# A recurrent head's state and outputs one pipeline step later, the state ahead of the centring, and two groups of weight loads moved

### What does this kernel compute?

```python
xn = rms_norm(x, norm_w[l, 0])
u = xn @ w_in[l]          # retention q/k/v/gate, HGRN2 q/f_fwd/f_bwd/i/gate, Fourier channels, three branch gates
...
log_f, k = hgrn2_gate(z, lb)               # f = lb + (1-lb) sigmoid(z), k = 1 - f, per direction
b = jnp.cumsum(gc, axis=2)                 # decays within a chunk
...
state = (state * jnp.exp(b_last)[:, :, 0, :, None]
         + jnp.einsum('bhsd,bhse->bhde', kc * jnp.exp(b_last - b), vc))
...
ho = _rms(ho_f + ho_b) * hgrn_norm_w[l]
y_hgrn = (ho * jax.nn.silu(hg)) @ w_hgrn_o[l]
mix = (g_ret * y_ret + g_hgrn * y_hgrn + g_fft * y_fft) @ w_out[l]
```

### What was edited?

The pipeline has 20 steps. The state of head h moves to even step 2h + 4 and its outputs to odd step 2h + 5. VectorE does the state before the centring of the same step. The inverse roots (the exponent of h_rstd) and the final product of head h - 1 stand in the step of state h, the roots between the two exponents of ScalarE. In output steps without values, q and the gate projection stand one slot earlier between the outputs. Four branch gates instead of two fill the last two steps, two of them with weights in the merge's buffers, and the merge computes four instead of six. In the first layer the q, k and gate weights of retention's first head are loaded after x tiles 9 and 13 are normed. The Fourier branch's first gate weights get a buffer that is free before its last transform.

```diff
@@ -270,10 +271,10 @@
     f_wfn = tile("f_wfn", fa, [8, D], BF16)
     m = Map(POOL_B)
     f_mb = m("f_mb", [8, S], BF16)
-    f_wga = Ring([m("f_wga%d" % i, [8, 128], BF16) for i in range(2)], [sem("f_wga_in%d" % i) for i in range(2)])
+    f_wga = Ring([tile("f_wga0", fcg, [8, 128], BF16), m("f_wga1", [8, 128], BF16)], [sem("f_wga_in%d" % i) for i in range(2)])
...
@@ -429,10 +430,14 @@
             if h > 0:
                 e.wait_ge(*pe.after("v", l, h - 1, 7))
             e.dma_start(out=r_wv, in_=wcols(dwin[l], C_RV + h * 512, 512)).then_inc(*wv_in.load())
+            if l == 0 and h == 0:
+                e.wait_ge(*dve.after("xn", 0, 0, 9))
             e.dma_start(out=r_wq, in_=wcols(dwin[l], C_RQ + h * 256, 256)).then_inc(*wqk_in.load())
             e.dma_start(out=r_wk, in_=wcols(dwin[l], C_RK + h * 256, 256)).then_inc(wqk_in.sems[0], 16)
             if h > 0:
                 e.wait_ge(*pe.after("g", l, h - 1, 3, 3))
+            elif l == 0:
+                e.wait_ge(*dve.after("xn", 0, 0, 13))
             e.dma_start(out=r_wg[0], in_=wcols(dwin[l], C_RG + h * 512, 256)).then_inc(*wg_in.load())
             e.dma_start(out=r_wg[1], in_=wcols(dwin[l], C_RG + h * 512 + 256, 256)).then_inc(wg_in.sems[0], 16)
             if h > 0:
...
 
-    NSTEP = 19
+    NSTEP = 20
 
     GROUPS = (1, 2, 0, 3)
-    MERGE = (2, 3, 4, 5, 6, 7, 0, 1)
+    MERGE = (3, 5, 6, 7, 0, 1, 2, 4)
+    FIRST = (0, 1, 2, 4)
 
...
             u += [("v", vg, 2 * vh + 1)] if v else []
             u += [("gt", i - 2)] if 2 <= i < 18 else []
-            u += [("mg", i - 16, k) for k in range(2)] if i == 16 else []
-        return u + [("mg", 1, k) for k in range(2)]
+            u += [("mg", 2 * (i - 18) + n, k) for n in range(2) for k in range(2)] if i >= 18 else []
+        return u
 
     hunits = h_units()
...
                 e.wait_ge(*pe.after("v_", l, 3, 3))
                 e.dma_start(out=h_wv, in_=wcols(dwin[l], C_GA + 1024, 256)).then_inc(*hwv_in.load())
-            if i >= 3 and i % 2 == 1:
-                h = (i - 3) // 2
+            if i == 18:
+                e.wait_ge(*dve.after("hk", l, 15))
+                for n in range(2):
+                    e.dma_start(out=h_mw.tile(14 * l + n), in_=wcols(dwin[l], C_GA + 1024 + FIRST[2 + n] * 128, 128)).then_inc(*h_mw.load())
+            if i >= 4 and i % 2 == 0:
+                h = (i - 4) // 2
                 e.wait_ge(*act.after("mu", l, h))
                 for m in range(1, 16):
                     for d in range(2):
...
-        e.wait_ge(*dve.after("hk", l, 15))
         for p in range(8):
             c = MERGE[p]
-            for i in (0, 1) if p < 6 else (1,):
-                if p >= 2:
-                    e.wait_ge(*pe.after("hga", l, p - 2, 3))
+            for i in (0, 1) if p < 4 else (1,):
+                if p == 1:
+                    e.wait_ge(*pe.after("mg", l, 3, 1))
+                elif p >= 2:
+                    e.wait_ge(*pe.after("hga", l, (0, 1, 2, 2, 3, 3)[p - 2], 3))
                 if i == 0:
...
 
         def project(kind, i):
+            last = i + 2 * (kind == "gt") - 18
+            if last >= 0:
+                branch_gate(2 * last + (kind in ("q", "gt")), int(kind in ("zb", "gt")))
+                return
             h, s = i // 2, i % 2
...
-            if i >= 17:
-                branch_gate(i - 17, 0)
-                branch_gate(i - 17, 1)
-            if i % 2 == 1:
-                h = (i - 3) // 2
+            if i % 2 == 0:
+                h = (i - 4) // 2
                 project("zf", i)
                 project("zb", i)
                 if h >= 0:
@@ -967,8 +982,9 @@
                     for n in range(8, 15):
                         update(h, n)
             else:
-                h = (i - 4) // 2
+                h = (i - 5) // 2
                 c = h >= 0
+                v = i % 4 == 1
                 project("zf", i)
                 if c:
                     scores(h, 0)
@@ -976,18 +992,26 @@
                 if c:
                     outputs(h, 0)
                     scores(h, 1)
-                values(i, 0)
+                if v:
+                    values(i, 0)
+                else:
+                    project("q", i)
                 if c:
                     outputs(h, 1)
                     scores(h, 2)
-                project("q", i)
+                if v:
+                    project("q", i)
+                else:
+                    project("gt", i - 2)
                 if c:
                     outputs(h, 2)
                     scores(h, 3)
-                values(i, 1)
+                if v:
+                    values(i, 1)
                 if c:
                     outputs(h, 3)
-                project("gt", i - 2)
+                if v:
+                    project("gt", i - 2)
                 if c:
                     squares(h, 0)
                     squares(h, 1)
...
@@ -1066,7 +1090,11 @@
                     e.wait_ge(*r_st.landed(32 * l + 28 + n))
             e.activation(out=h_sq[:, GROUPS[j], :], in_=ps[6 + j % 2], func=AF.Square)._wait_ge(*pe.after("o", l, h, j)).then_inc(*act.step("hsq", l, h, j))
 
-        def exponents(i, h):
+        def inverse(h):
+            for k in range(2):
+                e.activation(out=h_rstd[:, k, :], in_=h_rstd[:, k, :], func=AF.Exp, scale=-0.5)._wait_ge(*act.after("rln", l, h, k)).then_inc(*act.step("rst", l, h, k))
+
+        def exponents(i, h, prev):
             p = i - 1
             if 0 <= p < 16:
                 for d in range(2):
@@ -1085,8 +1113,8 @@
                     if h > 0:
                         e.wait_ge(*dve.after("fin", l, h - 1, k))
                     e.activation(out=h_rstd[:, k, :], in_=pt[:, (4 + 2 * k) * 512:(6 + 2 * k) * 512], func=AF.Ln, scale=1.0 / 128, bias=epsb)._wait_ge(*pe.after("hss", l, h, k)).then_inc(*act.step("rln", l, h, k))
-                for k in range(2):
-                    e.activation(out=h_rstd[:, k, :], in_=h_rstd[:, k, :], func=AF.Exp, scale=-0.5)._wait_ge(*act.after("rln", l, h, k)).then_inc(*act.step("rst", l, h, k))
+            if prev is not None:
+                inverse(prev)
             if 0 <= p < 16:
                 for d in range(2):
                     e.wait_ge(*act.after("ep", l, p, d))
...
@@ -1253,18 +1293,20 @@
         for i in range(NSTEP):
             p = i - 1
             more = 0 <= p < 16
-            if i % 2 == 1:
-                h = (i - 3) // 2
+            if i % 2 == 0:
+                h = (i - 4) // 2
                 if more:
                     sums(p, 0)
                     sums(p, 1)
-                    centre(p)
                 if h >= 0:
                     state(h)
                 if more:
+                    centre(p)
                     decayed(p)
+                if h >= 1:
+                    finish(h - 1)
             else:
-                h = (i - 4) // 2
+                h = (i - 5) // 2
                 c = h >= 0
                 if c:
                     select(h, 0)
@@ -1284,8 +1326,7 @@
                     gated(h, 3)
                 if more:
                     decayed(p)
-                if c:
-                    finish(h)
+        finish(7)
         for p in range(8):
             c = MERGE[p]
             for g in range(NG):
...
@@ -1321,9 +1362,10 @@
         e.dma_start(out=f_row, in_=dfrow[:, :]).then_inc(*ftab_in.load())
         e.wait_ge(*pe.after("fz", l, 3, 3))
         e.dma_start(out=f_wfn, in_=dwfn[l].rearrange("(c p) n -> p c n", p=128)).then_inc(*wfn_in.load())
-        e.wait_ge(*pe.after("fp", l, 7))
         for c in range(8):
-            if c >= 2:
+            if c == 1:
+                e.wait_ge(*pe.after("fp", l, 7))
+            elif c >= 2:
                 e.wait_ge(*pe.after("fga", l, c - 2, 3))
             e.dma_start(out=f_wga.tile(8 * l + c), in_=wcols(dwin[l], C_GA + 2048 + c * 128, 128)).then_inc(*f_wga.load())
             if c == 1:
```

More of the change, by code:

```diff
@@ L257, in program @@
     f_row = m("f_row", [520], BF16)
+    fcg = m.off
     f_cg = m("f_cg", [2, 2, 256], BF16)
@@ L272, in program @@
     f_mb = m("f_mb", [8, S], BF16)
-    f_wga = Ring([m("f_wga%d" % i, [8, 128], BF16) for i in range(2)], [sem("f_wga_in%d" % i) for i in range(2)])
+    f_wga = Ring([tile("f_wga0", fcg, [8, 128], BF16), m("f_wga1", [8, 128], BF16)], [sem("f_wga_in%d" % i) for i in range(2)])
     mwo = m.off
     f_sg = [tile("f_sg%d" % i, fq + 2048 * i, [512], F32) for i in range(2)]
-    assert mwo + 16384 <= fa
+    assert mwo + 16384 <= fcg
     m = Map(MRG_B)
@@ L821, in hgrn_pool @@
                     src = dwho[l].rearrange("(h p) n -> p h n", p=128)[:, :, c * 128:(c + 1) * 128]
-                e.dma_start(out=h_mw.tile(14 * l + (2 * p + i if p < 6 else 6 + p)), in_=src).then_inc(*h_mw.load())
+                e.dma_start(out=h_mw.tile(14 * l + (2 + 2 * p + i if p < 4 else 6 + p)), in_=src).then_inc(*h_mw.load())
             if p >= 2:
@@ L936, in squares, with branch_gate @@
```

(70 more changed lines are left out.)

### Where does the old version spend its time?

One profiled execution on the slowest core, in us unless ns is written; L12 is line 12 of the kernel. 1 busy time (PEld: TensorE's weight loads), 2 busy tenths in 40 slices (PEclk: granted clock), 3 DMA queues, 4 the chain that ended last, 5 costly groups with the idle time before them and its releaser, 6 DMA issues.

```text
span 4361.5 us, 55005 instructions; the slowest of 8 cores (4343.5 to 4361.5 us)
## 1 busy us (share of the span) xinstructions
PE 3943.3 (90%) x21168; PEld 1934.4 (44%) x21168; DVE 2418.6 (55%) x3033; ACT 1845.3 (42%) x2365; POOL 583.4 (13%) x846
## 2 busy tenths in 40 slices
PE   4999999887869899999979999998887698999999
PEld 2444444454544444444434444444555444444444
DVE  4555541276664547898444555314667545379962
ACT  4332331466662215555323332315666613165541
POOL 0000001134322000111000000011243310001100
PEclk9999999988879999999989999999898899999999
DMA  5212115522108335554332211272221263265542
GB/s 132 36 20 28 25 21 88 64 25 35 28 20 139 60 41 174 59 58 75 107 65 37 33 24 23 33 102 34 35 25 25 68 109 47 37 185 56 57 85 102
DMA packets 385696, 263.57 MB, mean 60 GB/s; under 512 B 277152, under 2 KB 334880, under 8 KB 385184
## 3 DMA queue, kind: packets, MB, share of 16 engines
q0 software_dynamic: 339360, 125.33, 26.0%
q1 hardware_dynamic: 46080, 134.72, 9.5%
HBM read 327.64 MB, written 57.67 MB: 88 GB/s over the span
## 4 chain that ended last, share of the span: by engine, by line
PE 75%; DVE 9%; ACT 8%; issue 5%; DMA 2%; POOL 1%; ACTq 0%; DVEq 0%; SPq 0%; POOLq 0%
PE pt L1666 14%; PE pt L1682 7%; PE pt L534 5%; PE pt L455 5%; PE pt L579 5%; PE pt L853 4%; PE pt L461 3%; PE pt L867 3%; PE pt L1405 3%; PE pt L1408 3%; PE pt L574 3%; PE pt L553 3%; PE pt L1343 3%; PE pt L1016 2%; PE pt L1005 2%
## 5 line engine op out<-in xcount | busy, mean ns | idle before, releaser
L1666 PE MATMUL pt<-xnT,u_w 128*128 128x512 bf16 x2816 | 610.9, 380 | 3.4 <-ACT xnT L1577 3.4
L853 PE MATMUL pt<-xnT,h_w 128*128 128x512 bf16 x2048 | 469.6, 385 | 0.0
L1666 PEld LDWEIGHTS pt<-xnT,u_w 128*128 128x128 bf16 x2816 | 275.9, 98 | 336.9 <-issue 7.0
L1705 ACT ACTIVATE u_hc<-pt,prm 128x512 f32<-128x512 f32 x352 | 273.4, 779 | 252.2 <-PE pt L1666 252.1
L811 POOL TENSOR_SCALAR h_R<-h_T,h_mh 128x128 bf16<-128x128 f32 x480 | 279.9, 596 | 333.0 <-DVE h_T L1216 327.6
L853 PEld LDWEIGHTS pt<-xnT,h_w 128*128 128x128 bf16 x2048 | 199.9, 100 | 231.7 <-issue 14.2
L1682 PE MATMUL pt<-u_wdn,u_actT 128*128 128x512 bf16 x1344 | 295.3, 379 | 0.0
L455 PE MATMUL pt<-r_wv,xnT 128*128 128x512 bf16 x1024 | 237.5, 389 | 38.6 <-DMA r_wv<-w_in 16.1
L1722 DVE SCALAR_TENSOR_TENSOR u_hc<-pt,prm,u_hc 128x1023 f32<-128x1023 f32 (+1 forms) x176 | 225.8, 1283 | 53.1 <-ACT u_hc L1705 39.5
L534 PE MATMUL pt<-xnT,r_wg 128*128 128x512 bf16 x1024 | 227.5, 379 | 9.7 <-ACT r_V L593 9.7
L579 PE MATMUL pt<-r_roT,r_wro 128*128 128x512 bf16 x1024 | 231.5, 379 | 0.0
(11 more groups left out here) (257 smaller groups left out, 6975.5 us busy)
## 6 DMA issues: line engine op xcount, KB each, us to landing
u_w<-w_up POOLq DMA_DIRECT2D x88, 256.0 KB, 5.0
mret<-r_stg SPq DMA_DIRECT2D x64, 256.0 KB, 3.0
h_w<-w_in POOLq DMA_DIRECT2D x64, 256.0 KB, 6.5
h_mr<-mret SPq DMA_DIRECT2D x64, 256.0 KB, 5.7
xs<-o_yb SPq DMA_DIRECT2D x32, 512.0 KB, 3.5
d_xb<-xs SPq DMA_DIRECT2D x32, 512.0 KB, 3.9
u_wdn<-w_down POOLq DMA_DIRECT2D x44, 256.0 KB, 5.9
r_wv<-w_in POOLq DMA_DIRECT2D x8, 1024.0 KB, 12.1
```

The source lines that it names most:

```text
L853: r = e.matmul(ps[b + j], lhsT=h_w.tile(w)[:, k, :], rhs=xnT[:, k, g * 512:(g + 1) * 512], start=k == 0, stop=k == 7)
L1666: r = e.matmul(ps[i * 4 + g], lhsT=w[:, k, :], rhs=xnT[:, k, g * 512:(g + 1) * 512], start=k == 0, stop=k == 7)
L1705: e.activation(out=hc[i][:, g * 512:(g + 1) * 512], in_=ps[i * 4 + g], func=AF.Identity, scale=cw, bias=cb)._wait_ge(*pe.after("up", l, f, ...
```

### How long did it take before?

| | before |
|---|---|
| time, median of 3 (us) | 4384.61 (4382.99 to 4480.61) |
| the profiled execution's own time (us) | 4363.07 |
| span of its slowest core (us) | 4361.5 |
| TensorE busy | 3943.3 us, 90% |
| VectorE busy | 2418.6 us, 55% |
| ScalarE busy | 1845.3 us, 42% |
| GpSimd busy | 583.4 us, 13% |
| mean granted TensorE clock, this core | 0.961 |
| chain of waits, by engine | PE 75%, DVE 9%, ACT 8%, issue 5%, DMA 2%, POOL 1% |

### What was predicted before the run?

The prediction took ScalarE and VectorE, not TensorE, to bound the recurrent heads. It summed +8 us (recurrent part), -12 us (Fourier gate's weights) and -14 us (first norm's loads) to -18 us: 4367 us, 8 times in 10 between 4305 and 4412 us.

### Faster or slower?

Run time went up by 3.2%.

| | before | after |
|---|---|---|
| time, median (us) | 4390.44 (5 runs, 4382.99 to 4507.61) | 4525.77 (5 runs, 4520.64 to 5046.62) |
| ratio to before | | 1.0317, 95% interval 1.0286 to 1.0348 |
| span of the slowest core in the profiled execution (us) | 4361.5 | 4524.1 |
| TensorE busy | 90% | 87% |
| mean granted TensorE clock, cores of the profiled execution | 0.960 to 0.962 | 0.946 to 0.948 |

The change made the kernel 3.2% slower. The highest times of both columns belong to executions in which one die ran at a lower clock, and this ratio and those of the experiments leave such executions out. The profiled executions lie further apart than the medians, 162.6 us against 135.3 us, as the one of the kernel before (4363.07 us) was faster than all five in the table.

A forecast was written before the change was run, and what follows sets the result against it.

The forecast's parts named there:

- the loop of the recurrent heads: Recurrent heads: TensorE is not the limit, busy 99.7 of 122.8 us per pair; the loop runs through ScalarE and VectorE.
- VectorE's order: Recurrent state step: centring, an exponent and queries now follow the state, the finish precedes the masks; some 4 us per head lost.
- The credit for the shorter turn and the better filled output step: Recurrent heads: a shorter turn and better filled output step take back some 3 us per head.
- TensorE's wait for the keys: Recurrent stage: moving the state one step back removes this wait, 73.8 us over both layers, but most turns up next door.
- The extra step: Recurrent pipeline: one more step costs about 20 us per layer, paid back by filling and a lighter tail.
- the filling: End of the recurrent pipeline: two more branch gates, 14 us of matmuls taken out of the merge, help repay the extra step.
- lighter tail: End of the recurrent pipeline: a lighter tail, about 10 us, helps repay the extra step.
- The Fourier gate's weights: Fourier gate: the wait for its first weights, 11.7 us in all, goes; counted as a sure gain of 12 us.
- The loads beside the first norm: First norm: four waits for x, 8.2 us each, lie beside weight loads; moving those loads saves about 14 us, a sure gain.
- The rival that was named: TensorE's idle before outputs grows to 10 us, its clock falls, heads lose 5 us: about 4440 us; over 2% slower got 0.04.

### Why was the prediction wrong?

The prediction was 4367 us, a small gain; measured were 3.2% more than before, 4525.77 us against 4390.44 us in the medians and 4524.1 us against 4361.5 us in the spans of the profiled executions. All of the loss lies in the recurrent stage, 95.3 us in the first layer and 96.5 us in the second. Two causes of similar size, each repeated from head to head, make up 84.1 and 88.8 us of that: with both repaired the stage took 547.7 and 543.9 us, against 631.8 and 632.7 us in the changed kernel and 536.5 and 536.2 us before. In what is left are 14 us of matmuls per layer that moved here from the merge.

**Main cause, the copies.** The prediction's sum had no term for GpSimd. The step that failed is the claim that the loop of the recurrent heads runs through ScalarE and VectorE alone: GpSimd's scaled copies of the state give the state's eight buffers back, so they are in the loop as soon as they are late. The change moved the copies into the steps in which GpSimd also issues its weight loads, in five of the eight heads behind a load that waits for TensorE's first projection of the next step. In the first layer the copies of these heads began 9 to 13 us after their first input was ready, where they had begun with the state's chain; the chain broke for 6.0 to 9.65 us in each of them, and TensorE's scores waited for its end. With only that load moved behind the copies the profiled span fell from 4524.1 to 4428.6 us and the recurrent stage by 48.1 and 51.5 us; with the centring already put back ahead of the state, the same move brought 39.2 and 40.6 us. The reverse shows the same: the kernel before with such a hold in the same ten heads took 35 us per layer more in the recurrent stage.

**The second cause, VectorE's order, was named but priced too low.** The prediction said that with the state ahead of the centring, the centring and an exponent stand behind the state, and that the finish (a head's final product, 2.35 us) stands ahead of the masks; it charged 4 us per head for both. From the end of the state's chain to the first mask it had been 6.8 us and became 15.7 us. Of these 8.9 us, 6.2 us came from the centring and the exponent (15.7 us against 9.5 us with the centring put back) and 2.3 us from the finish (9.5 us against 7.2 us with the finish behind the masks). With the copies on time the centring's place cost 36.0 and 37.3 us per layer, the finish's another 7.5 and 7.1 us: some 5.5 us per head.

**The credit for the shorter turn and the better filled output step, 3 us per head,** was about right once the causes are taken away: with the copies on time, the centring put back and the finish behind the masks, two pairs of heads took 117.5 and 118.1 us, against 123.2 and 122.8 us for the same heads before, which is 2.4 to 2.9 us per head. In the changed kernel as it stands none of it can be seen. TensorE's wait for the keys (73.8 us in both layers) did go, but the unit behind the transposes is then turned away by ScalarE, which has to evict the sigmoids first: that wait rose from 7.9 to 39.9 us in the first layer.

**The extra step** was priced at 20 us per layer, paid back by the filling and a lighter tail. In the run with the copies on time, the copies of head 0 begin 103.2 us after the first projection where they began 78.7 us after it before: 24.5 us, near the estimate. The 14 us out of the merge came to the full (94.2 to 80.1 us). The lighter tail, priced at 10 us, depends on VectorE's order: from the copies of head 5 to the first product of the merge it took 150.7 us before, 155.0 us in the run with the copies on time, 143.3 us with the centring put back as well and 140.3 us with the finish behind the masks too. The very end of it is longer in all of these: behind the last head's copies 33.4 us before and 43.6 us in the run with the copies on time, where the first gate weights of the merge, issued behind those copies, cost TensorE a wait of 7.2 us.

**The Fourier gate's weights**: the step was that 11.7 us of waiting go. The wait did go, but 6.2 us of it came back as a wait for the last Fourier sums (f_y), and the stretch up to the gate shortened by 1.8 and 2.1 us. About 4 us of 12.

**The loads beside the first norm** were to save 14 us and saved none: over the eight cores the stage behind began at 802.8 to 808.5 us, against 797.3 to 805.3 us before and 800.0 to 805.9 us with the loads put back. The step that failed is reading four waits on the chain of waits (the first of them 12.40 us, the others 8.2 us) as time that the other loads had added. ScalarE's waits for x in sum were 14.8 us before and 15.0 us after: the waits were fewer and longer, not shorter in sum.

**The rival that was named** was an idle stretch of TensorE before the outputs that grows to 10 us, upon which the clock falls, each head loses 5 us and the time is 4440 us. The stretch came: the longest was 15.8 us. The price was mostly not the clock's, though. With the copies on time the longest stretch was still 15.6 us, yet the clock over a pair of heads was 0.88, against 0.89 before, and TensorE was busy for 94.9 us, less than the 99.7 us before; that run lost its time waiting, and that its 4428.6 us lie near 4440 us is luck. In the changed kernel, with both causes, the clock over a pair was 0.82 and TensorE busy for 104.6 us: 5 of the 26.9 us that a pair lost.

### What carries over to other kernels?

When work moves to another step of a software pipeline, list what each engine, the helpers and the issuers of transfers too, already does in that step, in its program order, and what each of those instructions waits for: here a weight load in untouched code, whose wait used to cost nothing, came to stand ahead of work on the loop and cost 40 to 50 us per layer. Price a new order by the distance on one engine between two fixed points, such as the end of a recurrence and the first instruction that TensorE waits for, not by the instructions that were swapped. And sum an engine's waits for a transfer before calling a wait on the chain a saving.

### What was not expected of the hardware?

A load that GpSimd itself issues, 0.87 us of its time, kept every copy behind it from starting for as long as the load's own wait lasted, 34.07 us in the trace, and for the last 13 us of it a copy had its input ready; the two share no data. The two causes, each of which looked able to hide the other, nearly added up: 3.2% with both, 0.9% and 1.2% with one each (their intervals overlap), and 0.6% faster than before with neither. And idle stretches of TensorE of up to 15.6 us before the outputs did not by themselves make its matmuls slower over a pair of heads: 94.9 us busy at a mean clock of 0.88.
